# Software pipelining of a mixture-of-experts loop: the second layer of an item behind the first layer of the next, weights loaded in that order

**Profiler page.** The page is one execution under the profiler, slowest core; times in us unless marked ns, Lnnn a source line. Parts: engine busy times, 40 slices in busy tenths (PEclk is TensorE's granted clock), DMA queues, the critical chain, the costliest instruction groups (busy, mean ns, idle before and its releaser), DMA issues.

```text
span 1286.4 us, 15242 instructions
## 1 busy us (share of the span) xinstructions
PE 1198.5 (93%) x5859; PEld 550.1 (43%) x5859; DVE 434.8 (34%) x893; ACT 211.3 (16%) x344; POOL 41.4 (3%) x32
## 2 busy tenths in 40 slices
PE   5999999999999999998899999998999999999986
PEld 2888888865333333333233333333333333333321
DVE  0574322335422433222234232233323223423223
ACT  1313421203111111111111111111111111111102
POOL 0001531000000000000000000000000000000000
PEclk9999999999999999999999999999999999999998
DMA  9944555697899999999959999999997899999994
GB/s 348 307 132 147 204 205 197 219 249 297 341 430 427 430 426 431 426 429 428 428 244 427 430 426 430 427 429 428 429 428 313 362 428 430 428 428 429 427 429 193
DMA packets 63688, 465.30 MB, mean 362 GB/s; under 512 B 7505, under 2 KB 32178, under 8 KB 36018
## 3 DMA queue, kind: packets, MB, share of 16 engines
q1 hardware_dynamic: 58448, 460.24, 87.0%
q10 hardware_dynamic: 5090, 4.49, 1.6%
q0 software_dynamic: 128, 0.26, 0.1%
HBM read 462.09 MB, written 1.05 MB: 360 GB/s over the span
## 4 chain that ended last, share of the span: by engine, by line
PE 63%; DMA 33%; ACT 2%; DVE 1%; issue 1%; SPq 0%; ACTq 0%; DVEq 0%
DMA ring<-in_w 31%; PE bank L814 24%; PE bank L488 11%; PE bank L895 10%; PE bank L510 3%; PE bank L865 3%; PE bank L778 2%; PE bank L680 2%; PE bank L711 2%; PE bank L785 2%; PE bank L477 2%; DMA ring<-in_w_ada 1%; ACT gatesT L1645 1%; PE bank L903 1%; PE bank L508 1%
## 5 line engine op out<-in xcount | busy, mean ns | idle before, releaser
L814 PE MATMUL bank<-ring,gatesT 128*64 128x512 f32 x2176 | 481.5, 595 | 27.3 <-DMA ring<-in_w 26.8
L814 PEld LDWEIGHTS bank<-ring,gatesT 128*64 128x64 f32 x2176 | 150.8, 137 | 331.3 <-issue 274.9
L895 PE MATMUL bank<-ring,gatesT 128*64 128x512 f32 x1088 | 242.4, 598 | 29.8 <-ACT gatesT L1645 29.8
L1350 DVE TENSOR_TENSOR ybT<-bank,modreg 128x512 f32<-128x512 f32 x68 | 43.8, 687 | 457.6 <-PE bank L814 457.6
L895 PEld LDWEIGHTS bank<-ring,gatesT 128*64 128x64 f32 x1088 | 77.9, 137 | 170.7 <-issue 170.7
L488 PE MATMUL bank<-hT,ring 128*128 128x256 f32 x640 | 140.8, 379 | 0.0
L488 PEld LDWEIGHTS bank<-hT,ring 128*128 128x128 f32 x640 | 120.4, 190 | 16.2 <-issue 0.4
L1640 ACT ACTIVATE gatesT<-gatesT 128x512 f32<-128x512 f32 x34 | 21.4, 631 | 506.6 <-DVE gatesT L1354 506.6
L1340 DVE TENSOR_TENSOR x_sb<-x_sb,bank 128x512 f32<-128x512 f32 x136 | 84.3, 682 | 3.1
L1366 DVE TENSOR_TENSOR gatesT<-bank,area 128x512 f32<-128x512 f32 x34 | 23.5, 692 | 179.4 <-PE bank L895 179.4
L865 PE MATMUL bank<-gatesT 64*128 64x512 f32 x280 | 69.6, 615 | 0.6 <-ACT gatesT L1650 0.6
(11 more groups left out here) (279 smaller groups left out, 701.5 us busy)
## 6 DMA issues: line engine op xcount, KB each, us to landing
ring<-in_w SPq DMA_DIRECT2D x192, 2048.0 KB, 19.9
ring<-in_w_ada SPq DMA_DIRECT2D x24, 1024.0 KB, 8.5
ring<-in_w_in SPq DMA_DIRECT2D x20, 1024.0 KB, 5.5
ring<-in_w_out SPq DMA_DIRECT2D x4, 1024.0 KB, 12.3
ring<-in_w_branch_gdn SPq DMA_DIRECT2D x4, 512.0 KB, 4.8
ring<-in_w_branch_lru SPq DMA_DIRECT2D x4, 512.0 KB, 5.9
area<-modreg ACTq DMA_DIRECT2D x28, 64.0 KB, 6.9
x_sb<-in_x SPq DMA_DIRECT2D x2, 512.0 KB, 5.4
```

Of the source, the lines that this page charges most:

```text
L814: mm = pe.matmul(bank[bU[half]][64 * group:64 * group + 64, :], hsel[:, k % 4, C64 * (k // 4):C64 * (k // 4) + C64], w[:, at:at + 512], st ...
L895: mm = pe.matmul(bank[bY][64 * group:64 * group + 64, :], actT[:, k % 4, 64 * (k // 4):64 * (k // 4) + 64], w[:, kk, 512 * group:512 * gro ...
L1350: ins = v.tensor_tensor(yb_flat[:, 512 * half:512 * half + 512], bank[bU[half]][:, :], bias_now[:, half, :], ALU.add)
```

**Starting point.**

- time, median of 3 runs: 1290.08 us (1286.69 to 1291.59)
- profiled execution, its own time: 1288.24 us
- its span: 1286.4 us
- TensorE busy: 1198.5 us (93%)
- VectorE, ScalarE, GpSimd busy: 434.8, 211.3, 41.4 us
- DMA moved: 465.30 MB
- first layer, TensorE (L814): 481.5 us busy, idle 27.3 us before it, 26.8 of them on the DMA of the weights
- second layer, TensorE (L895): 242.4 us busy, idle 29.8 us before it, all on ScalarE's L1645
- scatter (L865), gather (L778), TensorE: 69.6, 64.2 us busy
- chain that ended last, by engine: PE 63%, DMA 33%, ACT 2%, DVE 1%

**Reference program.**

```python
def expert_block(args):              # one expert on its tokens
    xblk, e = args
    u = xblk @ w1[e] + b1[e]         # w1[e]: 1024 x 2048, 8.4 MB
    return swiglu_clamped(u) @ w2[e] + b2[e]    # w2[e]: 1024 x 1024, 4.2 MB

def swiglu_clamped(u):
    u_glu = jnp.minimum(u[..., ::2], 7.0)
    u_lin = jnp.clip(u[..., 1::2], -7.0, 7.0)
    return u_glu * jax.nn.sigmoid(1.702 * u_glu) * (u_lin + 1.0)

top_val, top_idx = lax.top_k(logits, 4)
gate = jax.nn.softmax(top_val, axis=-1)
out = sum of expert outputs, each times its gate (as the kernel does it)
```

**Change tried.** TensorE now does, in a pass of the loop, the first layer of item i+1, then the gather, the turn of the gates, the second layer of item i, the turns and the scatter. The loads go in runs (a run is one expert, whatever the number of its items): w1 of the next run, then w2 of the run before; where the run before has more than one item, its w2 goes first. Semaphores of landings are now counted by run; GpSimd, idle until then in this stage, waits for them and passes them on to TensorE by item (`w_ready`). The tables that this needs (loads landed by item, expert and first item of each run) come from a few small matmuls and VectorE operations ahead of the loop. The router's weights share a buffer with another small matrix, to make room.

```diff
-            def load_expert(e, wait_free):
-
-                for c in range(0, SLOTS, 2):
-                    wait_free(c)
-                    dst = ring[:, slot_of(c):slot_of(c) + 2, :].rearrange("p s n -> p (s n)")
...
+            def load_pair(e, c):
...
+            def load_first(e, passes):
+
+                for c in range(0, KD, 2):
+                    sp.wait_ge(w_used[c // 2], passes)
+                    load_pair(e, c)
+
+            def load_second(e, passes):
+
+                for c in range(KD, SLOTS, 2):
+                    sp.wait_ge(w_used[c // 2], passes)
+                    load_pair(e, c)
...
-            load_expert(0, first_free)
-            load_expert(1, lambda c: sp.wait_ge(w_used[c // 2], 1))
+            for c in range(0, SLOTS, 2):
+                first_free(c)
+                load_pair(0, c)
+            load_first(1, 1)
             wait_evac(sp, "table")
-            n_items = sp.value_load(table_i[0:1, ITEMS:ITEMS + 1], min_val=E, max_val=ITEMS - 1)
-            with sp.Fori(STATIC, n_items) as i:
-                now = sp.value_load(table_i[0:1, ds(i, 1)], min_val=0, max_val=E - 1)
-                before = sp.value_load(table_i[0:1, ds(i - 1, 1)], min_val=0, max_val=E - 1)
-                with sp.If(now != before):
-
-                    load_expert(now, lambda c: sp.wait_ge(w_used[c // 2], i))
+            n_runs = sp.value_load(run_count, min_val=E, max_val=ITEMS - 1)
+            with sp.Fori(STATIC, n_runs) as m:
+                now = sp.value_load(run_expert[0:1, ds(m, 1)], min_val=0, max_val=E - 1)
+                before = sp.value_load(run_expert[0:1, ds(m - 1, 1)], min_val=0, max_val=E - 1)
+                begun_at = sp.value_load(run_first[0:1, ds(m, 1)], min_val=STATIC, max_val=ITEMS - 1)
+                before_at = sp.value_load(run_first[0:1, ds(m - 1, 1)], min_val=1, max_val=ITEMS - 1)
+                with sp.If(begun_at != before_at + 1):
+
+                    load_second(before, before_at)
+                    load_first(now, begun_at)
                 with sp.Else():
 
-                    for pair in range(SLOTS // 2):
-                        sp.wait_ge(w_used[pair], i)
-                        sp.sem_inc(w_loaded[pair], 16)
+                    load_first(now, begun_at)
+                    load_second(before, before_at)
+            load_second(sp.value_load(run_expert[0:1, ds(n_runs - 1, 1)], min_val=0, max_val=E - 1),
+                        sp.value_load(run_first[0:1, ds(n_runs - 1, 1)], min_val=1, max_val=ITEMS - 1))
...
             with pe.Fori(0, last) as i:
-                turns(i, True)
+                pe.wait_ge(S["hsel_ready"], i + 2)
+                pe.wait_ge(S["u_read"], i + 1)
+                layer1(i + 1, lambda k: None)
+                pe.wait_ge(S["sel_ready"], i + 3)
+                pe.wait_ge(S["actT_ready"], i + 1)
+                gather(bAT).then_inc(S["gathered"], 1)
+                turn_gates(i)
                 layer2(i)
-                layer1(i + 1, lambda k: None)
-            turns(last, False)
+                pe.wait_ge(S["hn_ready"], i + 2)
+                turn(bHS, hn_cols).then_inc(S["hsel_turned"], 1)
+                turn_activation(i + 1)
+                pe.wait_ge(S["y_ready"], i + 2)
+                pe.wait_ge(S["sgT_ready"], i + 2)
+                scatter("scattered")
+            turn_gates(last)
             layer2(last)
...
             with v.Fori(0, last) as i:
-                now = v.value_load(table_i[0:1, ds(i + 1, 1)], min_val=0, max_val=E - 1)
-                expert(i, lambda: next_bias(i, now))
+                now = v.value_load(item_expert[0:1, ds(i + 1, 1)], min_val=0, max_val=E - 1)
                 v.wait_ge(S["gathered"], i + 1)
                 select(lambda t: pos_i[:, t, ds(i + 2, 1)])
+                turn_bias(i + 1, ds(now, 1))
+                activate(i + 1)
+                take_y(i)
                 v.wait_ge(S["sg_turned"], i + 1)
                 gates(lambda t: pos_i[:, t, ds(i + 1, 1)], lambda t: gate_i[:, t, ds(i + 1, 1)])
-            expert(last, lambda: add_scattered(last + 1))
+                add_scattered(i + 2)
+            take_y(last)
...
             with a.Fori(0, last) as i:
-                expert(i, True)
-            expert(last, False)
+                gate(i + 1)
+                take_gathered(i + 2)
+                take_gates(i)
+                take_turned(i + 2)
+            take_gates(last)
...
+            def landed(pairs, loads):
+
+                for n in pairs:
+                    g.wait_ge(w_loaded[n], loads)
+                    g.sem_inc(w_ready[n], 1)
+
+            def loads_of(i):
+                return g.value_load(item_loads[0:1, ds(i, 1)], min_val=16, max_val=16 * ITEMS)
+
+            first, second = range(KD // 2), range(KD // 2, SLOTS // 2)
+            landed(first, 16)
+            wait_evac(g, "table")
+            last = g.value_load(pass_end, min_val=E - 1, max_val=ITEMS - 2)
+            with g.Fori(0, last) as i:
+                now, following = loads_of(i), loads_of(i + 1)
+                landed(first, following)
+                landed(second, now)
+            landed(second, loads_of(last))
```

More of the change, by code:

```diff
@@ L186, in hybrid_block @@
         w_ba = sb("w_ba", [P, KD, 32])
-        wr_sb = sb("wr_sb", [P, KD, E])
+        wr_sb = w_ba
         small = sb("small", [P, 640])
         idx_u = sb("idx_u", [P, 2 * 8], U32)
-        table_i = sb("table_i", [1, ITEMS + 2], I32)
+        table_i = sb("table_i", [1, 4 * ITEMS + 2], I32)
         def view(t, at, shape):
@@ L263, in hybrid_block @@
         cmp_end, one_hot = xc_flat[0:E, 704:704 + ITEMS], xc_flat[0:E, 752:752 + ITEMS]
+        begun, run_hot = xc_flat[0:E, 896:896 + ITEMS], xc_flat[0:E, 944:944 + ITEMS]
+        run = xc_flat[64:65, 896:896 + ITEMS]
+        item_expert, item_loads, run_expert, run_first = (table_i[0:1, ITEMS * n:ITEMS * n + ITEMS] for n in range(4))
+        pass_end, run_count = table_i[0:1, 4 * ITEMS:4 * ITEMS + 1], table_i[0:1, 4 * ITEMS + 1:4 * ITEMS + 2]
         key_diag, before = xc_flat[0:E, 800:800 + E], xc_flat[0:E, 832:832 + E]
@@ L294, in hybrid_block @@
         cnt = col(272, 8)
-        n_tok, n_item, key, end, start, start64 = (cnt[0:E, n:n + 1] for n in range(6))
+        n_tok, n_item, runs, key, end, run_end, start, run_at = (cnt[0:E, n:n + 1] for n in range(8))
+        counts, ends, starts = (cnt[0:E, n:n + 2] for n in (1, 4, 6))
+        start64 = col(621)[0:E, :]
         kinds, rank, total = (col(615 + 2 * n, 2)[0:E, :] for n in range(3))
@@ L309, in hybrid_block @@
         w_loaded = [sem(f"w_loaded{i}") for i in range(SLOTS // 2)]
+        w_ready = [sem(f"w_ready{i}") for i in range(SLOTS // 2)]
         w_used = [sem(f"w_used{i}") for i in range(SLOTS // 2)]
         names = """const_in stage_in x_in bias_in bias_late masks_in ba_zero ba_in norm_in y_zero row_in gate_w_in
-            router_in late_in b2_in b1_in o_read bias_ready bias_picked lin_ready dve_chain act_chain pool_chain sqrt_x xn_ready sig_c cb_ready ba_read sp_in sp_exp g_ready gbc_ready
+            router_in late_in b2_in b1_in bias_ready bias_picked lin_ready dve_chain act_chain pool_chain sqrt_x xn_ready sig_c cb_ready ba_read sp_in sp_exp g_ready gbc_ready
             diff_ready decay_ready conv_sig qkv_ready z_sig ss_ready rs_sqrt kn_ready U0_ready mask_ready
@@ L406, in _ @@
                         .then_inc(loaded, 16)
-            def load_expert(e, wait_free):
-                for c in range(0, SLOTS, 2):
-                    wait_free(c)
-                    dst = ring[:, slot_of(c):slot_of(c) + 2, :].rearrange("p s n -> p (s n)")
[L413 to L418, removed]
+            def load_pair(e, c):
+                dst = ring[:, slot_of(c):slot_of(c) + 2, :].rearrange("p s n -> p (s n)")
+                if c < KD:
+                    rows = w1[0, ds(e, 1), c * P:(c + 2) * P, :].rearrange("a (p s) n -> p (a s n)", s=2)
+                else:
+                    k = 2 * (c - KD)
+                    rows = w2[0, ds(e, 1), k * P:(k + 4) * P, :].rearrange("a (p k) n -> p (a k n)", k=4)
+                sp.dma_start(dst, rows).then_inc(w_loaded[c // 2], 16)
+            def load_first(e, passes):
[6 more added lines that the diff above has]
+                    load_pair(e, c)
             def first_free(c):
@@ L800, in _, with layer1 @@
             ended(pe.matmul(bank_of("keys")[0:E, 0:E], ones[0:E, 0:E], key_diag, start=True, stop=True), "keys")
[L802 to L806, removed]
+            def layer1(i, between):
                 for k in range(KD):
                     if k % 2 == 0:
-                        pe.wait_ge(w_loaded[k // 2], 16 * i + 16)
+                        pe.wait_ge(w_ready[k // 2], i + 1)
                     w = ring[:, slot_of(k), :]
@@ L825, in tables @@
                     open_bank(pe, "end")
-                    ended(pe.matmul(bank_of("end")[0:E, 0:1], before, n_item, start=True, stop=True), "end")
```

(107 more changed lines are left out.)

4 lines of the change are left out of this document (1 added, 3 removed).

**Outcome.** About level: a run takes 0.29% less time than it did.

| | before | after |
|---|---|---|
| time, median of 20 runs each, measured together | 1290.13 us (1286.69 to 1292.51) | 1285.95 us (1283.78 to 1289.47) |
| ratio | | 0.9971, 95% interval 0.9963 to 0.9978 |
| profiled execution | 1288.24 us, span 1286.4 us | 1286.45 us, span 1284.7 us |
| chain, PE and DMA | 63% and 33% | 58% and 38% |

The kernel is 4.2 us faster, 0.3%. The two profiled executions differ by only 1.8 us: that of before was one of the shorter of its kernel. So sums from the traces are held against 1.7 us of span, and the medians are quoted beside them.

What follows compares the result with a forecast made beforehand. The prediction took the loads, 29.38 us of DMA an expert, to bound most of the expert stage, so the DMA engines' rests counted. Its terms, -5.8 - 3.9 + 2.0 + 0.7 = -7.0 us, gave 1283 us, range 1277 to 1289 us.

Steps and rivals of the forecast that it cites:

- faster by over 0.5%: Whole kernel: the outcome given chance 0.52, against 0.41 for within 0.5% and 0.07 for slower by over 0.5%.
- The wait on ScalarE in each item: Expert stage, ahead of the second layer: 0.88 us an item, off the path because loads take 29.38 us an expert.
- TensorE's shorter item buys nothing by itself: Expert stage: TensorE's item falls from 27.01 to some 26.2 us, and 34 of them gain nothing by themselves.
- Rests at the double experts: Experts with a second item: DMA engines rest 10.0 us instead of about 12.9, saving 2.9 us twice, 5.8 us.
- the two shares that were quoted for it: DMA shares in the profile before, 0.89 of 14 us and 0.53 of 24 us, given for rests of about 12.9 us.
- The start: Start of the expert stage: about 0.7 us lost, as the third expert waits for the second's first layer.
- The end: After the last loads: 3.9 us less, but 2.0 us back as the last expert's w2 waits for the second layer before.
- Only half a layer follows the last landing: Kernel's end: 3.7 us of second layer behind the last landing, where it had ended 7.6 us behind; 3.9 us less.
- 2.5 us from a pair's last use to the next transfer: Load queue: delay assumed between a weight pair's last use and the next transfer, when following loads through a double expert.
- Sum: Whole kernel: -5.8 at the double experts, -3.9 and +2.0 at the end, +0.7 at the start, -7.0 us.
- GpSimd's passing of the landings to TensorE: Each item: with TensorE's new waits, might hold it up 4 us, to 30.2 instead of 29.4 us, 34 times; kernel 1317 us.

Runs made afterwards that it cites:

- both moves at the start: Kernel after, with ScalarE's sigmoid of item 0 ahead of the token copy and TensorE's scatter of item 0 ahead of the turns: 1283.28 us, ratio 0.9948.

**Why the prediction was right in direction and too large.**

The kernel went from 1290.13 to 1285.95 us, where 1283 us had been forecast, 7 us less; that it would be faster by over 0.5%, held likeliest, did not come. **The main cause of the gain** is that the DMA engines, which pace most of the expert stage at 29.38 us an expert, rest less at the two experts that have two items each (the double experts): 20.8 us in all instead of 27.9. This takes both the new order of the loads and TensorE's shorter item. **The main cause of its being small** is that 3.9 us of these 7.1 are given back at the start of the stage, where the loads wait for a late first pass.

- *"The wait on ScalarE in each item is off the path, TensorE's shorter item buys nothing by itself": right where the loads set the pace, too strong as a whole.* The item fell from 27.01 to 26.07 us, and the loads kept their 29.38 us an expert. But a matmul put in to make the item 27.27 us took the whole gain away (ratio to the kernel before 1.0000, 0.9990 to 1.0009), by rests of 12.1 instead of 10.4 us at each double expert. Shorter item and new order of loads work together in those 7.1 us, and no run adds just one of the two to the kernel before.
- *Rests at the double experts, forecast 5.8 us less (two of 10.0 instead of 12.9 us): right in mechanism, 7.1 us by the traces (two of 10.4 instead of 14.0 and 13.9 us).* The two parts of a rest came out as forecast, 3.6 to 4.0 us and 6.4 to 6.8 us against 3.1 and 6.9. The rest before was taken too short: the two shares that were quoted for it, 0.89 of 14 us and 0.53 of 24 us, make 12.5 and 12.7 us and not 12.9, and both stretches leave out the edges. The order of the loads carries it: with w1 always loaded ahead of w2 of the expert before, also where that expert has two items, the kernel took 1323.14 us, with rests of 27.0 and 28.9 us at the two.
- *The start, forecast 0.7 us more: this is the step that failed, 3.9 us by the trace.* I took the first layer of item 1 to start as early as the second layer of item 0 had. But in the kernel after, ScalarE got the copy of the next item's tokens ahead of the first sigmoid, and with it the sigmoid's table load of 1.28 us; TensorE stood idle for 2.7 us where it had been idle for 0.9, its clock fell to 1.2 GHz (0.57 of the full clock on average over 4 us), and the first layer began 8.8 us behind the gather. With the sigmoid put first alone the kernel took 1282.89 us (ratio 0.9945, 0.9930 to 0.9960), and with the scatter moved up too 1283.28 us and a rest of 1.5 instead of 5.2 us. The first interval lies clear of that of the kernel after (0.9963 to 0.9978), the second, 0.9932 to 0.9965, overlaps it by a hair; the rest of both traces is shorter. So the kernel without this one misplaced line takes what had been forecast, but that agreement is partly luck: the double experts gave 1.3 us more than forecast and the end 2.9 us less, and the rest of the match lies inside the spread.
- *The end, forecast 1.9 us less: wrong in sign, 1.0 us more by the trace.* "Only half a layer follows the last landing" was right, and is 3.65 us at full clock. But the last two pairs landed later than forecast, and the clock fell, by which the last second layer took 8.78 us instead of 7.09. It had fallen before the change too (8.51 us), and the forecast of 3.7 us supposed the full clock. In the kernel with the sigmoid first and the scatter moved up it did not fall, and there the end was 0.8 us shorter than before the change. I had counted 2.5 us from a pair's last use to the next transfer and started from a landing as if it were the last byte. With the last second layer freed from VectorE's additions (1287.39 us, no gain) the trace shows the landings bare: the first pair, free at 1255.0 us, had landed at 1263.4, 3.5 us over the 4.9 that a pair takes at full speed, and the second landed at 1269.1 us, 5.7 us behind the first. The engines stood almost still from 1254 to 1256 us (16 GB/s), and they moved nothing any more from 1268 us, 1.1 us ahead of that last landing.
- *Sum.* -7.1 + 3.9 + 1.0 = -2.2 us, against -1.7 us between the two spans; that the gather ahead of the loop began 0.6 us later (337.40 instead of 336.77 us) is as much as the difference. With the sigmoid first and the scatter moved up the same sum is +0.2 at the start, -6.0 at the double experts and -0.8 at the end, -6.6 us, against -6.7 us between the spans. The medians, over 20 executions each, say -4.2 us. The 2 us between -2.2 and -4.2 lie inside the spread of one kernel (5.8 us), and no trace here divides them further.
- *GpSimd's passing of the landings to TensorE, feared as the way to 1317 us, costs nothing on the way*: TensorE's matmuls begin in the pace of the loads as before, 29.38 us apart.

The wait for the table load fits the Trainium skill: the page "ScalarE: Activation LUTs", section "What ACT_TABLE_LOAD costs", has about 1283 ns for the load, as measured here. It adds some 1.38 us of drain; here it is 1.31 us from the end of the copy (339.93 us) to the start of the sigmoid (341.24 us), so no such drain shows.

The delay at the end can be held against the Trainium skill, page "DMA: Bandwidth & Descriptors", section "Anatomy of one DMA", which adds some 2.0 us of fixed cost to the transfer, for DMAs issued by GpSimd. By its figures a pair of 2.1 MB would take an estimated 6.8 us from issue to landing on that path. Measured on the sync engine's queue, in the kernel with the last second layer freed, it was 8.3 us (issued at 1255.06, landed at 1263.4), and the measurement decides.

**What to carry to other kernels.**

Where loads set the pace and a ring holds just one set of weights, forecast a reordering by the moments in which slots come free, not by the waits that it removes on TensorE: list each load with the use that frees its slot, and count the rests. Then go through the first and the last pass by themselves. Work that the loop hides is bare there, and the order of one engine's work ahead of the loop (here a copy ahead of a sigmoid, where the loop has the sigmoid first) can cost about half the gain (3.9 of 7.1 us of rest). An item may also have less to spare than its distance to the pace of the loads says: here it had 3.3 us, and 1.2 us of it was worth the whole gain.

**What the runs showed of the hardware that I had not expected.**

- TensorE's clock fell from 2.4 to 1.2 GHz around short idle times: after 2.7 us without work, in two pieces, between 339 and 343 us, and after 2.66 us at 1262 to 1264 us, where 32 matmuls then took 8.78 us. In the kernel with both moves at the start TensorE stood idle for the same 2.66 us ahead of the same matmuls and they took 7.09 us; with the sigmoid alone put first they took 8.78 us again. So the same idle time is followed by a fall in one profiled execution and not in another, and that is worth 1.7 us. Over the 20 executions of the kernel after, the mean granted clock lay between 0.993 and 0.998; the longest, 1289.47 us, had the lowest.
- A table load that stood directly behind other work of ScalarE, with its data already there, cost its 1.28 us on the path; the same load ahead of a long wait ran 11 us early and cost nothing.
- A queue that had run dry took 8.3 us to land 2.1 MB, where pairs in a full queue landed 4.9 us apart.
